# Output projection of two attention layers: which tiles are summed in halves and which whole

**Profile.** One profiled execution on the slowest core, in us unless ns is written; L12 is line 12 of the kernel. 1 busy time (PEld: TensorE's weight loads), 2 busy tenths in 40 slices (PEclk: granted clock), 3 DMA queues, 4 the chain that ended last, 5 costly groups with the idle time before them and its releaser, 6 DMA issues.

```text
span 3390.1 us, 47139 instructions
## 1 busy us (share of the span) xinstructions
PE 3309.4 (98%) x18750; PEld 2792.8 (82%) x18750; DVE 1870.6 (55%) x3335; ACT 1416.1 (42%) x2517; POOL 1681.5 (50%) x996
## 2 busy tenths in 40 slices
PE   8999999999999999999998999999999989999998
PEld 5767788887888898988777999899987769997776
DVE  4366775423222386842667576657624666682564
ACT  4533323423322353533445354435434455352543
POOL 4323446564544455655525565556546346564442
PEclk9999999999999999999999999999999999999999
DMA  7212234442344423334212323332333123233211
GB/s 285 70 49 66 96 97 131 145 143 76 129 153 143 140 93 100 108 102 116 79 35 91 100 100 105 95 113 93 107 111 104 33 71 107 94 110 102 69 63 56
DMA packets 102217, 345.95 MB, mean 102 GB/s; under 512 B 12173, under 2 KB 12557, under 8 KB 101838
## 3 DMA queue, kind: packets, MB, share of 16 engines
q1 hardware_dynamic: 101200, 341.10, 30.8%
q10 hardware_dynamic: 798, 1.85, 0.1%
HBM read 336.08 MB, written 2.10 MB: 100 GB/s over the span
## 4 chain that ended last, share of the span: by engine, by line
PE 88%; DVE 5%; ACT 3%; issue 1%; DMA 1%; POOL 1%; SPq 0%; DVEq 0%; ACTq 0%
PE ps L1479 17%; PE ps L1481 16%; PE ps L1480 16%; PE ps L1515 8%; PE ps L1516 8%; PE ps L1517 8%; PE ps L1542 2%; PE ps L1544 2%; PE ps L1543 2%; PE ps L1829 2%; PE ps L1856 1%; PE ps L1839 1%; ACT t L1931 1%; POOL t L3181 1%; PE ps L1748 1%
## 5 line engine op out<-in xcount | busy, mean ns | idle before, releaser
L3181 POOL TENSOR_TENSOR t<-t,t 128x1024 fp32r<-128x1024 f32 (+2 forms) x408 | 926.5, 2277 | 1160.0 <-ACT t L1916 1150.7
L1479 PE MATMUL ps<-t,t 128*128 128x512 f32 x2608 | 1045.8, 401 | 12.7 <-POOL t L3181 7.1
L1481 PE MATMUL ps<-t,t 128*128 128x512 f32 x2608 | 1025.9, 393 | 0.0
L1480 PE MATMUL ps<-t,t 128*128 128x512 f32 x2608 | 1024.7, 393 | 0.0
L3191 POOL TENSOR_TENSOR t<-t,t 128x512 fp32r<-128x512 f32 x440 | 570.3, 1324 | 367.2 <-ACT t L1931 367.2
L1515 PE MATMUL ps<-t,t 128*128 128x256 f32 x2464 | 696.3, 283 | 20.0 <-POOL t L3191 7.2
L1516 PE MATMUL ps<-t,t 128*128 128x256 f32 x2464 | 695.8, 282 | 0.0
L1517 PE MATMUL ps<-t,t 128*128 128x256 f32 x2464 | 694.2, 282 | 0.0
L1479 PEld LDWEIGHTS ps<-t,t 128*128 128x128 f32 x2608 | 492.6, 189 | 142.3 <-issue 23.9
L1481 PEld LDWEIGHTS ps<-t,t 128*128 128x128 f32 x2608 | 491.9, 189 | 110.3
L1480 PEld LDWEIGHTS ps<-t,t 128*128 128x128 f32 x2608 | 492.7, 189 | 103.9 <-issue 1.7
(11 more groups left out here) (325 smaller groups left out, 3608.1 us busy)
## 6 DMA issues: line engine op xcount, KB each, us to landing
t<-in_w_f1i SPq DMA_DIRECT2D x88, 512.0 KB, 3.7
t<-in_w_f2i SPq DMA_DIRECT2D x88, 512.0 KB, 3.7
t<-in_w_ada SPq DMA_DIRECT2D x72, 512.0 KB, 4.3
t<-in_w_ffi SPq DMA_DIRECT2D x44, 512.0 KB, 3.6
t<-in_w_f1o SPq DMA_DIRECT2D x32, 512.0 KB, 3.7
t<-in_w_f2o SPq DMA_DIRECT2D x32, 512.0 KB, 3.9
t<-in_w_gate SPq DMA_DIRECT2D x24, 512.0 KB, 3.8
t<-in_w_out SPq DMA_DIRECT2D x48, 256.0 KB, 2.5
```

The costliest lines, as they stand in the source:

```text
L1479: e.matmul(out, wh[:, at], X.hi[c][:, 0:N], start=c == first, stop=False)
L1480: e.matmul(out, wh[:, at], X.lo[c][:, 0:N], start=False, stop=False)
L1481: m = e.matmul(out, wl[:, at], X.hi[c][:, 0:N], start=False, stop=c == final)
L3181: e.tensor_tensor(k.WL[k.slot[n]][:, 0:w], k.raw[:, j % NRAW, 0:w], f(k.WH[k.slot[n]][:, 0:w]), ALU.subtract).then_inc(*k.rest.inc(('rest' ...
```

**Timings so far.**

- median (2 runs): 3390.11 us (3388.13 to 3392.08)
- profiled execution, its time / its span: 3391.9 / 3390.1 us
- TensorE matmul busy: 3309.4 us, 98%
- VectorE / ScalarE / GpSimd busy: 1870.6 / 1416.1 / 1681.5 us
- granted TensorE clock over the span: 0.99
- one 512-column matmul (L1480): 393 ns
- rounding of weights on ScalarE, 1024 wide (L1916): mean 976 ns
- subtraction on GpSimd, 1024 wide (L3181): mean 2277 ns

**Task.**

```python
x = x + 0.5 * swiglu(rmsnorm(x, ffn1_norm), ffn1_w_gate_up, ffn1_w_down)
# mixer, h = rmsnorm(x, mix_norm)
fq, fk, fv, ff, dq, dk, dv = split(h @ w_in)
o_f, o_d = causal_block_attention(q_f, k_f, v_f, cum_f, q_d, k_d, v_d, lam)
o_d = rmsnorm(o_d, subln) * (1.0 - lambda_init)
x = x + concatenate([o_f, o_d], axis=-1) @ w_out
x = x + 0.5 * swiglu(rmsnorm(x, ffn2_norm), ffn2_w_gate_up, ffn2_w_down)
```

**Patch.** Output tiles 0 to 4 are no longer computed as two halves: their diff half leaves the generator, and they are summed over all 8 inner tiles behind attention, diff heads first. The generator keeps the diff halves of tiles 5 to 7. Behind these it begins tiles 0 and 1: seven of their eight inner tiles, one per step, in the order 4, 5, 6, 7, 0, 1, 2, where inner tile 0 waits until seven heads are out. Inner tile 3 follows behind attention. The two tiles hold a PSUM bank each and a weight slot each until then. Once all scores are issued, the generator is moved on once more behind a weighted sum that does not end a head. A begun tile opens with the weight splits up to itself only; the splits for the next two are issued when it closes.

```diff
+WHOLE = 5
+LATE = (4, 5, 6, 7, 0, 1, 2, 3)
@@ def attend
             if qt == at.blocks(h)[-1]:
                 on.head_out(at, h)
                 at.out += 1
+            elif scored == total and at.tag != 'm':
+                next(beside, None)
@@ def second, projections()
-        for n in range(KT):
+        for n in range(WHOLE, KT):
             on.T(('outd_' + L, n), 'out' + L, n, at.OA, kt=4, first=4)
             on.part(res, n, ('outd_' + L, n))
             yield
             yield
+        for c in (4, 5, 6, 7, 0, 1, 2):
+            while c == 0 and at.out < 7:
+                yield
+            for n in range(2):
+                on.T_some(('out2_' + L, n), 'out' + L, n, at.OA, LATE, (c,))
+                yield
@@ behind attention
     for n in range(KT):
-        on.T(('out2_' + L, n), 'out' + L, n, at.OA, kt=4)
+        if n < WHOLE:
+            on.T_some(('out2_' + L, n), 'out' + L, n, at.OA, LATE, LATE[7:] if n < 2 else LATE)
+        else:
+            on.T(('out2_' + L, n), 'out' + L, n, at.OA, kt=4)
         renew(on, res, n, ('out2_' + L, n), ('filled', ('fqk', L, 7)), m, 0)
@@ class Engine (weight splits of ScalarE and GpSimd)
+    def T_some(self, key, name, n, X, order, ks):
+        if ks[0] == order[0]:
+            self.opened[key] = self.unit('split', ('T', name, n, 0), 1024)
+            i, h = self.opened[key]
+            self.weights(i, h - LOOK)
+        if ks[-1] == order[-1]:
+            self.weights(*self.opened[key])
@@ class Tensor
+    def T_some(self, key, name, n, X, order, ks):
+        k = self.k
+        if ks[0] == order[0]:
+            self.opened[key] = self.unit('split', ('T', name, n, 0), 1024)
+        i, h = self.opened[key]
+        out = self.take(k.banks, *key, hold=True) if ks[0] == order[0] else self.bank(*key)
+        m = self.products(out, i, h, X, ks, 0, S, order[0], order[-1])
+        if ks[-1] == order[-1]:
+            m.then_inc(*k.filled.inc(('used', h), ('filled', key)))
+            k.banks.let(key)
```

More of the change, by code:

```diff
@@ L1162, in __init__ @@
         self.pos = self.h = 0
+        self.opened = {}
     def wait_ge(self, *event):
```

**Effect.** Change in run time: +0.52%.

| | before | after |
|---|---|---|
| median | 3391.08 us (8 runs, 3388.13 to 3393.61) | 3407.17 us (9 runs, 3404.44 to 3414.05) |
| ratio | | 1.0052, 95% interval 1.0041 to 1.0062 |
| profiled execution, span | 3390.1 us | 3402.6 us |
| VectorE busy, instructions | 1870.6 us, 3335 | 1882.2 us, 3325 |

The kernel became 16.1 us slower. By the limit of 2% that is "within 2%"; it lies outside the range that was forecast (3377 to 3400 us).

The account below looks back on a forecast made before the run. TensorE (PE), busy 98% of the span, was taken to bound the kernel. Per layer -1.0 + 2.6 - 2.2 - 0.5 = -1.1 us, two layers -2.2 us: 3388 us, range 3377 to 3400 us.

Parts of the forecast that it names:

- VectorE was behind; slower tiles let it catch up, and 2.2 us of lag and of the later stall go: Output tiles to tail: three tiles of 5.6 instead of 2.8 us clear VectorE's backlog before tile five; 2.2 us saved per layer.
- The begun tiles save 1.0 us of waits in attention per layer.: End of attention: 14 triples of matmuls from begun tiles fill PE's waits before weighted sums; 1.0 us saved per layer.
- Behind attention PE stands 2.6 us per layer.: Behind attention: PE waits for the last head's low part, then 1.1 us for the third tile's split; cost 2.6 us per layer.
- Less idling may give back 0.5 us of clock per layer.: Behind the stall on GpSimd, where the clock stood at 0.51: less idling returns 0.5 us per layer on average.
- The way to the slower side that was named: Attention: two held PSUM banks delay scores in five steps, about 0.8 us each; +5 us per layer, 3400 us.

**Why the prediction was wrong.**

The main cause of the outcome: TensorE (PE) stands 8.6 us longer in the two layers, at waits that the change created, and loses 5.4 us more by running matmuls at the lower of its two granted clock levels ("half clock"). That is 14.0 of the 16.3 us that the profiles show over three stages: attention, the output tiles behind it, and the tail, from the last output tile to the 84th matmul of the next feed-forward. When three of the waits were attacked at once (the ring of weight slots turned, the late closing of the begun tiles covered with other matmuls, one weight split issued earlier), the kernel took 3399.7 us instead of 3407.2, with 3.6 us less idling and 3.8 us less half clock.

Variants of the change divide the 16.1 us, each against the kernel before as measured beside it. With the five tiles summed whole behind attention, none of them begun in it, and the ring of weight slots turned so that the next feed-forward's first weights take a slot released early, the loss was 9.2 us. With the ring left as it fell it was 14.0 us, 4.9 more. With the two tiles begun as well, which is the change, it was 16.1 us, 2.1 more. The steps of 4.9 and 2.1 us are no larger than the intervals of the times; that the first is real rests on the waits in the traces. The 9.2 us are the price of having 60 matmuls per layer behind attention that were in it: attention idles 19.1 us in both layers together instead of 12.9, the half clock costs 7.7 instead of 4.9, and the tail idles 1.7 us less.

Per layer, the forecast was 1.1 us shorter and the stages came out 8.2 us longer. Of this miss of 9.3 us, 4.7 lie in the tail, 4.2 in attention and 0.4 in the output tiles.

**"VectorE was behind; slower tiles let it catch up, and 2.2 us of lag and of the later stall go" (2.2 us per layer saved).** This is the step that failed most. VectorE was not behind at tile 5. Timeline of VectorE, kernel before, layer 1:

```profile
2772.04 0.68 DVE L2889 SCALAR_TENSOR_TENSOR t<-ps,t 128x512 f32<-128x512 f32 x1
...
2774.34 0.69 DVE L2434 TENSOR_TENSOR ps<-t 128x512 f32<-128x512 f32 x1
...
2776.36 0.69 DVE L2454 TENSOR_TENSOR t<-ps,t 128x512 fp32r<-128x512 f32 x1 [1.33 <-ACT t L1931]
2776.97 0.68 DVE L2889 SCALAR_TENSOR_TENSOR t<-ps,t 128x512 f32<-128x512 f32 x1
```

The first line is the residual of tile 5, about 0.2 us behind PE (72 matmuls at 0.236 us after 2754.83). From there to the last residual (2782.25) VectorE took 10.2 us, where the prediction put its work at 8. The lag of 4.7 us arises wholly after tile 5, in the chain of the first weight sum: sum (L2434), rounding by ScalarE, low part (L2454). That chain has no backlog to lose, and the change lengthened it: from the residual of tile 5 to the last one it is now 12.5 us. Timeline of VectorE and ScalarE, kernel after, layer 1:

```profile
2788.01 0.69 DVE L2926 SCALAR_TENSOR_TENSOR t<-ps,t 128x512 f32<-128x512 f32 x1
...
2790.32 1.80 DVE L2471 TENSOR_TENSOR ps<-t 128x512 f32<-128x512 f32 x1
...
2793.59 0.62 ACT L1968 CAST t<-t 128x512 fp32r<-128x512 f32 x1 [2.28 <-PE ps L1518]
2794.11 0.58 ACT L1968 CAST t<-ps 128x512 fp32r<-128x512 f32 x1
2794.72 0.69 DVE L2491 TENSOR_TENSOR t<-ps,t 128x512 fp32r<-128x512 f32 x1 [2.61 <-ACT t L1968]
```

ScalarE's roundings (L1968) wait 2.28 us for PE, until tile 7 has released its slot. The prediction never asked where the ring of three weight slots stands after five units fewer. The tail, forecast 2.2 us shorter per layer, was 2.4 and 1.6 us longer. With the ring turned and no tile begun it was 19.9 and 20.8 us, against 19.9 and 21.1 before: even then 0.2 us per layer gained, not 2.2. There the first weight sum took 1.80 us instead of 0.69, as it does in the lines above; the last section says why.

**"The begun tiles save 1.0 us of waits in attention per layer."** This is the second step that failed, as it left out the waits that the begun tiles bring. The waits that they were to fill did go: before the weighted sums only the last one is left, 0.62 us, as forecast, 1.6 us less. But the new ones came to 2.9 us per layer (1.91 on the split of the second begun tile's weights, 0.97 for banks). Moving 18 matmuls (4.2 us) out should have shortened attention by 5.2 us with what was forecast to be saved; it shortened by 1.3 and 0.8. The work that stayed (time neither idle nor lost to the half clock) also grew dearer by about 1.4 us per layer (work of 313.1 us in both layers, where 318.6 less 8.5 of moved matmuls would be 310.1). The groups of three matmuls in which the begun tiles run are not the reason: with no tile begun it was 1.5 us per layer, and with only these two tiles whole, the same groups of three among them, 0.6. Its cause stays open.

**"Behind attention PE stands 2.6 us per layer."** Right in mechanism and close in size. It stood 1.40 us for the last head's low part, as forecast to 0.1 us, then 0.36 us or nothing for the split of the third tile instead of 1.1, as the matmuls between ran at half clock. With the ring turned they ran at full clock there, and the wait was 1.01 us. That half clock, 1.7 and 1.5 us, had not been counted. Covering the closing of the begun tiles with 12 matmuls of tile 2 took both away and shortened the stage from about 30 to 27.7 us, yet the kernel took 3408.8 us; in its profile the clock then fell in attention.

**"Less idling may give back 0.5 us of clock per layer."** Wrong in sign, as it hung on the first step: 2.7 us per layer more were lost.

**The way to the slower side that was named (two held banks delay the scores, the first stall behind attention stays, the clock falls; 3400 us)** was right in direction. Its bank waits were 0.97 us per layer and not 4, and it lacked the ring of weight slots and the wait on the begun tile's split.

What stays open: how the loss divides over the single waits, and above all why attention idles more. With the ring turned, the closing covered and one split issued earlier it still idles 17.7 us against 12.9. That two held banks cause this, alone or with the wide subtractions, is argued from the releasers of the waits. The kernels with no tile begun held no bank and idled 19.8 and 19.1 us there, but they also had 42 matmuls per layer less than the kernel after to fill it, so they do not settle it. No run left out alone the extra step of the generator once all scores are issued.

**What to carry to other kernels.**

When work units are merged or dropped, count where each ring (weight slots, banks) stands afterwards: whoever takes the next slot may now wait for the latest user instead of an old one. A tile held open through a stretch bound by waits occupies a slot and a bank there and may stall where it is closed: price these beside the fill that it gives. Here the two nearly cancelled (3407.2 us with two tiles begun, 3404.7 with none). Ask of a late engine whether it has a backlog or a chain: the idle time before its instructions tells, and slack upstream helps only a backlog.

**What the runs showed of the hardware.**

**VectorE is held up by a GpSimd subtraction, and GpSimd by VectorE.** A TENSOR_SCALAR of VectorE on 128x128 in SBUF takes 0.28 us. Timeline of GpSimd and VectorE, kernel after, layer 0:

```profile
1751.34 2.41 POOL L3218 TENSOR_TENSOR t<-t,t 128x1024 fp32r<-128x1024 f32 x1 [2.75 <-ACT t L1953]
...
1751.74 2.08 DVE L3074 TENSOR_SCALAR t<-t,t 128x128 f32<-128x128 f32 x1
1753.75 0.28 DVE L3076 TENSOR_SCALAR t<-t,t 128x128 f32<-128x128 f32 x1
```

The first took 2.08 us and ended with the subtraction; the second, of the same shape, took 0.28. The weight sum with two inputs in SBUF (L2471) likewise took 1.80 us instead of 0.69, started 0.05 us after a GpSimd instruction of 1.29 us. With no tile begun and the ring of weight slots turned it took 1.80 us too, and there the next rounding of ScalarE waited 0.33 us for it. In the kernel before the order was the other way round, timeline of VectorE and GpSimd, layer 1:

```profile
2774.34 0.69 DVE L2434 TENSOR_TENSOR ps<-t 128x512 f32<-128x512 f32 x1
2774.39 1.80 POOL L3205 TENSOR_TENSOR t<-t,t 128x512 f32<-128x512 f32 x1
```

VectorE's sum started first and took its 0.69 us, and GpSimd's instruction took 1.80 us instead of 1.30. The change made the last subtractions in attention 1024 wide (2.4 us) where they were 512 wide (1.3 us). Over the kernel the 48 instructions of the line of the first took 25.5 us, against 23.0 before, and the longest 2.09 us against 1.45. VectorE's busy time rose by 11.6 us with ten instructions fewer, so this line explains only 2.5 of them; where the rest comes from is open. The Trainium skill, "SBUF — State Buffer", section "SBUF: two separate sides", says that GpSimd and VectorE's instructions of a two-port mode or with two SBUF inputs exclude each other on a shared pair of ports for the whole instruction. The trace agrees: 2.08 against 0.28 us.

**The same wait brings the half clock in one kernel and not in another.** After the 1.91 us wait in attention the granted clock fell to the lower of its two levels (1.2 instead of 2.4 GHz) with the closing covered, and did not in the kernel after, on the same order of work up to there; it cost 3.4 us in a layer. The Trainium skill, "TensorE: Matmul & The Clock Gate", section "What's actually happening", says that what decides the clock runs freely and does not start anew with the kernel. No run here varied only the start, so that reason is not shown. Executions of one and the same kernel differ too: over nine of the kernel after the granted clock was 0.987 to 0.991 of full speed and the time 3404.4 to 3414.1 us, and the profile shown here is of the fastest. For the reader it means that one profile per kernel does not price a stall of 2 us to better than 3 us.
